# Hybrid decoder block on eight cores: merge and output projection by halves, rows times their factor rows ahead of the root, and the first head's best eight picks turned into row numbers first

## The chip, the cores and the metric

The kernel runs on the 8 cores of one Trainium2 chip. Each core takes every eighth token as its own (128 of 1024) and computes the result rows of these tokens alone; no core waits for another. The metric is the device time of the slowest core, in microseconds (us).

## The reference

One layer (D = 1024, T = 1024) conditioned on a vector c, cut here to what the change touches:

```
ada = silu(c) @ w_ada + b_ada             # shift1, scale1, gate1, shift2, scale2, gate2
h   = rmsnorm(x, g_pre_mix) * (1 + scale1) + shift1
y_sb = stick_breaking_attention(...) @ w_up_sb      # 8 heads
y_sa = sparse_top256_attention(...) @ w_up_sa       # 8 heads
y   = (sigmoid(gate_sb) * y_sb + sigmoid(gate_sa) * y_sa) @ w_out
x   = x + gate1 * rmsnorm(y, g_post_mix)
h   = rmsnorm(x, g_pre_ffn) * (1 + scale2) + shift2
s   = (h @ w_query) . sub_keys            # PEER: 8 heads, 2 sides of 128 keys
                                          # best 16 of each side, 16 x 16 sums, best 16 of them
y   = sum over 8 x 16 picks of softmax * gelu(h . expert_in[e]) * expert_out[e]
x   = x + gate2 * rmsnorm(y, g_post_ffn)
```

rmsnorm(y, g) is y / sqrt(mean(y^2) + eps) * g.

## The kernel before, in words

Everything is written out by hand with semaphores; each engine runs its own list in the order of the code, and no scheduler moves anything. All data is float32, and a 128x512 tile fills one PSUM bank.

**Until about 372 us on the slowest core:** ada columns, input projections for all tokens, the indexer's scores, the best 256 keys and both attentions.

**Merge.** TensorE multiplies the two attention outputs by their up weights: `up(0)` into banks 0 and 1, `up(1)` into banks 4 and 5 (L562, 32 records in all). VectorE multiplies each result by its sigmoid gate over 1024 columns (L1031, L1034) and adds them (L1036). TensorE meanwhile sums a row of ada over the partitions (`sum_parts(0, 2)`, L553), then waits for the whole sum, turns it in eight transposes (L573), ScalarE copies 1024 columns to SBUF (L787), and the output projection starts (L581, two chunks of weights, each into both halves of y in banks 0 and 1).

**First norm.** ScalarE squares each half of y with a sum (L793), adds eps (L796) and takes the root (L797). VectorE then takes the reciprocal (L1042), and for each half multiplies y by the reciprocal and the factor row gate1 * g (L1045, from PSUM) and adds x (L1047). The same helper `root_mean_square` gives the second norm over x, after which h2 is formed (L1056, L1058). The end of the kernel repeats the first norm for the result of PEER (L1137 to L1141).

**PEER.** `scores(c)` (L612, L305, L622) gives the key scores of head c; scores(0) and scores(1) run at once, the others after four picks of each head. `route(c)` on VectorE finds the best 16 of each side, the 256 sums and their best 16 (L1066 to L1078), turns the positions into expert numbers by eight operations over 16x16 tables (L1096 to L1106) and counts up `eid_ready`. GpSimd gathers one expert for each of the 128 tokens in one indirect DMA (L1195): 128 rows of 8 KB, input and output vector together, 1 MB; 128 of these gathers follow one another, over ten row buffers. For each pick VectorE forms the dot product (L1127), ScalarE the gelu (L832), VectorE a diagonal (L1119), and TensorE adds diagonal times row (L634); this frees the buffer.

**The weight ring.** SyncE loads weights in 2 MB chunks into three ring buffers; a chunk is issued when the one three before it is used up (`chunk_done`). The four chunks of w_query have numbers 18 to 21. Number 21, the last, is issued when the products of scores(1) are done (`qp_done` 2), and is needed first by scores(6).

## Time and profile before

| | |
|---|---|
| runs, us | 852.52, 851.73, 846.76; median 851.73 |
| span of the profiled execution, us | 852.8 on core 3, the slowest; 817.3 to 852.8 over the cores |
| TensorE, VectorE, ScalarE, GpSimd busy | 677.7, 521.9, 164.0, 188.8 us |
| moved by DMA | 206.08 MB, mean 242 GB/s |
| indirect DMA | 53.9% of the 16 engines' span |
| chain that ended last | TensorE 49%, DMA 30%, VectorE 14%, issue 4% |

No time beside the span is listed for the profiled execution itself. Its span is 0.3 us above the highest run and 1.1 us above the median, so nothing that can be measured lies around the span.

How to read it: the last 420 us are one stream of gathers, and the engines' shares over the whole span say little there. What matters is when this stream starts, whether the DMA engines rest in it, and what follows its end.

### The profile page before, as it was taken

The page shows a single profiled execution, that of the slowest core. Times are in us where ns is not written, and L with a number is a line of the kernel's source. Part 1 is how long each engine was busy: PE and PEld are TensorE (multiplying, and loading weights), DVE is VectorE, ACT ScalarE, POOL GpSimd, SP SyncE. Part 2 cuts the span into 40 slices and gives each one's busy share as a digit, 9 for nine tenths or more (in the row PEclk, how much of TensorE's full clock was granted, in tenths as well). Part 3 has the DMA queues.
Part 4 walks back from the last instruction along what each step waited for, and adds up shares of the span by engine and source line. Part 5 has one row for each costly group of instructions (what it writes and reads, how often), then busy time and mean ns, then how long its engine had stood idle before and what let it go on. Part 6 is the DMA issues. An engine that isn't in the chain of part 4 may idle for free.

```text
span 852.8 us, 6336 instructions; the slowest of 8 cores (817.3 to 852.8 us)
## 1 busy us (share of the span) xinstructions
PE 677.7 (79%) x2052; PEld 340.4 (40%) x2052; DVE 521.9 (61%) x1076; ACT 164.0 (19%) x389; POOL 188.8 (22%) x175
## 2 busy tenths in 40 slices
PE   3888989999999999999716868676687767739765
PEld 3835744444444467654503333242333323313221
DVE  5667773999995134421548566584856749476444
ACT  2043302100001235531212011020200202010001
POOL 1023110000000001200041534425253342625320
PEclk9998998888888999999958998989899898988998
DMA  8999673124213860027389999999999999999993
GB/s 233 317 332 336 211 237 115 50 99 148 98 50 81 288 198 1 1 78 229 138 263 340 335 338 337 334 331 336 338 334 314 337 339 340 332 328 340 336 339 136
DMA packets 28403, 206.08 MB, mean 242 GB/s; under 512 B 3665, under 2 KB 3665, under 8 KB 6865
## 3 DMA queue, kind: packets, MB, share of 16 engines
q0 software_dynamic: 21312, 153.63, 53.9%
q1 hardware_dynamic: 7056, 52.04, 18.8%
q8 instruction: 16, 0.26, 0.1%
q14 instruction: 17, 0.14, 0.0%
q10 hardware_dynamic: 2, 0.02, 0.0%
HBM read 205.14 MB, written 0.52 MB: 241 GB/s over the span
## 4 chain that ended last, share of the span: by engine, by line
PE 49%; DMA 30%; DVE 14%; issue 4%; ACT 2%; POOL 2%; SPq 0%; DVEq 0%; ACTq 0%
PE ps L634 13%; DMA kv_room<-in_experts,eid 11%; PE ps L370 8%; PE ps L441 8%; DMA h_room<-in_experts,eid 7%; DMA ada_room<-in_experts,eid 5%; PE ps L336 4%; DMA ring<-in_w_ada_cols 3%; DMA ring<-in_w_small 2%; PE ps L581 2%; PE ps L562 2%; PE ps L516 2%; PE ps L499 1%; PE ps L418 1%; PE ps L470 1%
## 5 line engine op out<-in xcount | busy, mean ns | idle before, releaser
L634 PE MATMUL ps<-kv_room,h_room 128*128 128x512 f32 x256 | 127.4, 637 | 43.2 <-DVE h_room L1119 43.2
L634 PE MATMUL ps<-h_room 128*128 128x512 f32 x208 | 109.0, 662 | 62.1 <-DVE h_room L1119 62.1
L1127 DVE CUSTOM_DVE_ANT_0 sig<-kv_room,later 128x1024 f32<-128x1024 f32 x64 | 78.3, 1224 | 67.7 <-DMA kv_room<-in_experts,eid 67.6
L1127 DVE CUSTOM_DVE_ANT_0 sig<-h_room,later 128x1024 f32<-128x1024 f32 x52 | 63.7, 1224 | 67.9 <-DMA h_room<-in_experts,eid 67.8
L1195 POOL DMA_INDIRECT h_room<-in_experts,eid x52 | 61.4, 1181 | 165.3 <-PE ps L634 98.5
L634 PEld LDWEIGHTS ps<-kv_room,h_room 128*128 128x128 f32 x256 | 48.9, 202 | 121.4 <-DVE h_room L1119 73.4
L1195 POOL DMA_INDIRECT kv_room<-in_experts,eid x64 | 74.8, 1169 | 97.3 <-PE ps L634 94.5
L634 PEld LDWEIGHTS ps<-h_room 128*128 128x128 f32 x208 | 40.3, 207 | 126.6 <-DVE h_room L1119 88.3
L832 ACT ACTIVATE h_room<-h_room 128x1 f32<-128x1 f32 x128 | 26.0, 203 | 312.4 <-DVE h_room L1127 312.4
L370 PE MATMUL ps<-h_room,ring 128*128 128x512 f32 x128 | 67.8, 701 | 1.2 <-ACT kv_room L708 0.8
L441 PE MATMUL ps<-ring,h_room 128*128 128x512 f32 x128 | 67.4, 699 | 0.0
L942 DVE SCALAR_TENSOR_TENSOR ada_row<-ada_room,small_sb,ada_row 128x512 f32<-128x512 f32 x64 | 48.1, 752 | 12.9 <-DMA ada_room<-in_w_ada_rest 9.0
L336 PE MATMUL ps<-ring,h_room 128*128 128x512 f32 x112 | 52.5, 625 | 2.9 <-ACT h_room L665 2.4
L370 PEld LDWEIGHTS ps<-h_room,ring 128*128 128x128 f32 x128 | 28.3, 222 | 39.6 <-issue 37.5
L1119 DVE TENSOR_SCALAR h_room<-consts_sb,h_room 128x128 f32<-128x128 f32 x128 | 43.9, 343 | 0.1
L441 PEld LDWEIGHTS ps<-ring,h_room 128*128 128x128 f32 x128 | 28.4, 222 | 38.1 <-issue 38.1
L1150 POOL DMA_DIRECT2D ada_room<-in_w_ada_rest x16 | 8.8, 548 | 152.4 <-DVE ada_row L942 145.2
L634 PE MATMUL ps<-ada_room,h_room 128*128 128x512 f32 x48 | 27.0, 690 | 19.1 <-DVE h_room L1119 19.1
L983 DVE MAX8 small_sb<-work 128x8 f32<-128x1024 f32 x32 | 39.3, 1228 | 1.1
L984 DVE MATCH_REPLACE8 work<-small_sb,work 128x1024 f32<-128x1024 f32 x32 | 38.7, 1208 | 0.0
L396 PE MATMUL ps<-ring,h_room 128*128 128x320 f32 x128 | 36.5, 447 | 0.0
L336 PEld LDWEIGHTS ps<-ring,h_room 128*128 128x128 f32 x112 | 22.0, 200 | 31.0 <-issue 26.9
(206 smaller groups left out, 814.5 us busy)
## 6 DMA issues: line engine op xcount, KB each, us to landing
ada_room<-in_w_ada_rest POOLq DMA_DIRECT2D x16, 1024.0 KB, 6.3
ring<-in_w_gate SPq DMA_DIRECT2D x4, 2048.0 KB, 12.0
ring<-in_w_query SPq DMA_DIRECT2D x4, 2048.0 KB, 9.9
ring<-in_w_ada_cols SPq DMA_DIRECT2D x3, 2048.0 KB, 19.9
h_room<-in_xT SPq DMA_DIRECT2D x16, 256.0 KB, 18.4
ring<-in_w_up SPq DMA_DIRECT2D x2, 2048.0 KB, 10.9
ring<-in_w_out SPq DMA_DIRECT2D x2, 2048.0 KB, 9.7
ring<-in_w_ada_cols SPq DMA_DIRECT2D x2, 1024.0 KB, 12.5
```

Of the source, the lines that this page charges most:

```text
L336: last = pe.matmul(bank(dst_bank), h_own(k), w[:, k, :], start=(k == 0), stop=(k == KC - 1))
L370: last = pe.matmul(bank(KSB_BANK[j] + half), w[:, k, j * P:(j + 1) * P], hT[:, k, half * HALF:(half + 1) * HALF], start=(k == 0), stop=(k ...
L396: last = pe.matmul(ps[:, SMALL_BANK[t % 3], 0:SMALL], hT[:, k, t * P:(t + 1) * P], w_s[:, k, :], start=(k == 0), stop=(k == KC - 1))
L441: last = pe.matmul(bank(4 + t % 4), hT[:, k, t * P:(t + 1) * P], w[:, k, :], start=(k == 0), stop=(k == KC - 1))
L634: last = pe.matmul(bank(half), diag[j % DIAGS], rows[j % ROWBUFS][:, D + half * HALF:D + (half + 1) * HALF], start=(j == 0), stop=(j == NP ...
L832: act.activation(gelus[:, j:j + 1], dots[:, j:j + 1], ACT.Gelu).then_inc(sem("gelu_done"), 1)
L942: ins = dve.scalar_tensor_tensor(block_cols, w, silu_c[:, j % 2 * 4 + k:j % 2 * 4 + k + 1], block_cols, ALU.mult, ALU.add)
L983: order(dve.max(top8, work[:]))
L984: order(dve.match_replace(work[:], top8, work[:], TAKEN))
L1119: dve.tensor_scalar(diag[j % DIAGS], ident, gelus[:, j:j + 1], gates[:, j:j + 1], ALU.mult, ALU.mult).then_inc(sem("diag_done"), 1)
L1127: dve.tensor_tensor_reduce(prod[j % 2], rows[j % ROWBUFS][:, 0:D], h2, 1.0, 0.0, ALU.mult, ALU.add, dots[:, j:j + 1]).then_inc(sem("dot_do ...
L1195: pool.indirect_dma_start(rows[j % ROWBUFS], None, I["experts"], bass.IndirectOffsetOnAxis(ap=eid[:, j:j + 1], axis=0)).then_inc(sem(f"row ...
```

## The change

Four pieces, with the same mathematics:

1. The merge is done in halves of 512 columns: `up` counts up after each half (`up_half_done`), VectorE multiplies and adds by halves, TensorE turns half 0, then sums the ada row, then turns half 1; ScalarE copies by halves, and the output projection's first chunk (which needs only half 0) may start once the turned half 0 is there.
2. First norm and last norm: y times its factor row is formed ahead of the root (`scale_y`), by halves, each after ScalarE's square of this half (`y_squared`); after the root one operation for each half multiplies by the reciprocal and adds x.
3. Head 0 only: once the first eight of the 256 sums are found, their positions are turned into expert numbers (`pick_rows(c, 0, 8)`), and the second eight are searched and turned later.
4. GpSimd waits for `eid_ready` before gathers 0, 8, 16, 32 and so on.

```diff
-                               (C_GATE, 4, "gate_done"), (C_UP, 2, "up_done"), (C_OUT, 1, "out_first_done")):
+                               (C_GATE, 4, "gate_done"), (C_OUT, 1, "out_first_done")):
+        if C_UP <= i < C_UP + 2:
+            return sem("up_half_done"), 2 * (i - C_UP + 1)
...
             up(1, oT_sa, 4)
-            sum_parts(0, 2)
-            pe.wait_ge(sem("merged_ready"), 1)
-            for k in range(KC):
-                last = pe.transpose(ps[:, 6 + k // 4, k % 4 * P:(k % 4 + 1) * P], t_sb[:, k * P:(k + 1) * P], ident)
-            last.then_inc(sem("mergedT_done"), 1)
-            pe.wait_ge(sem("mergedT_ready"), 1)
+            for half in range(2):
+                pe.wait_ge(sem("merged_ready"), half + 1)
+                transpose4(6 + half, in_halves(t_sb)[half]).then_inc(sem("mergedT_done"), 1)
+                if half == 0:
+                    sum_parts(0, 2)
             for n in range(2):
+                pe.wait_ge(sem("mergedT_ready"), n + 1)
...
-            act.wait_ge(sem("mergedT_done"), 1)
-            act.copy(mergedT, two(6)).then_inc(sem("mergedT_ready"), 1)
+            for half in range(2):
+                act.wait_ge(sem("mergedT_done"), half + 1)
+                act.copy(in_halves(mergedT)[half], bank(6 + half)).then_inc(sem("mergedT_ready"), 1)
...
+                    if n != 1:
+                        act.nop().then_inc(sem("y_squared"), 1)
...
+            def scale_y(scaled, part, before):
+                for half in range(2):
+                    dve.wait_ge(sem("y_squared"), before + half + 1)
+                    order(dve.tensor_tensor(in_halves(scaled)[half], bank(half), in_halves(part)[half], ALU.mult))
+            scale_y(y1, part_of(0), 0)
             dve.wait_ge(sem("root_ready"), 1)
             order(dve.reciprocal(norm[0][:, 4:5], norm[0][:, 3:4]))
...
-                order(dve.scalar_tensor_tensor(in_halves(y1)[half], bank(half), norm[0][:, 4:5], in_halves(part_of(0))[half],
-                                               ALU.mult, ALU.mult))
-                dve.tensor_tensor(in_halves(x_own[:])[half], in_halves(x_own[:])[half], in_halves(y1)[half],
-                                  ALU.add).then_inc(sem("x1_ready"), 1)
+                dve.scalar_tensor_tensor(in_halves(x_own[:])[half], in_halves(y1)[half], norm[0][:, 4:5],
+                                         in_halves(x_own[:])[half], ALU.mult, ALU.add).then_inc(sem("x1_ready"), 1)
...
+                order(dve.max(topv[:, 0, 0:8], grid))
+                order(dve.max_index(topp_v[:, 0, 0:8], topv[:, 0, 0:8], grid))
+                if c == 0:
+                    pick_rows(c, 0, PK // 2)
+                order(dve.match_replace(rest, topv[:, 0, 0:8], grid, TAKEN))
...
+                if c == 0:
+                    pick_rows(c, PK // 2, PK // 2)
+                else:
+                    pick_rows(c, 0, PK)
...
-                if j % (HPC * PK) == 0:
-                    pool.wait_ge(sem("eid_ready"), j // (HPC * PK) + 1)
+                if j == 0:
+                    pool.wait_ge(sem("eid_ready"), 1)
+                elif j == PK // 2 or j % PK == 0:
+                    pool.wait_ge(sem("eid_ready"), j // PK + (2 if j >= PK // 2 else 1))
```

`pick_rows(c, first, n)` is the old run of two bit operations, a cast, six table operations and the final one, over n picks instead of 16 (128 elements instead of 256 for n = 8).

TensorE between the last up product and the output projection, before (L562 up, L553 sum of the ada row, L573 transposes, L581 output projection):

```order
L562 MATMUL ps<-ring,kv_room 128x512 [waits ring_in0,oT_sa_ready]
L562 MATMUL ps<-ring,kv_room 128x512 x7
L553 MATMUL ps<-ada_row,consts_sb 128x512 [waits ada_summed]
L553 MATMUL ps<-ada_row,consts_sb 128x512
L573 MATMUL ps<-consts_sb,kv_room 128x128 [waits merged_ready]
L573 MATMUL ps<-consts_sb,kv_room 128x128 x7
L581 MATMUL ps<-ring,kv_room 128x512 [waits ring_in1,mergedT_ready]
```

and in the changed kernel (L564 up, L307 transposes, L555 sum, L583 output projection):

```order
L564 MATMUL ps<-ring,kv_room 128x512 [waits ring_in0,oT_sa_ready]
L564 MATMUL ps<-ring,kv_room 128x512 x7
L307 MATMUL ps<-consts_sb,kv_room 128x128 [waits merged_ready]
L307 MATMUL ps<-consts_sb,kv_room 128x128 x3
L555 MATMUL ps<-ada_row,consts_sb 128x512 [waits ada_summed]
L555 MATMUL ps<-ada_row,consts_sb 128x512
L307 MATMUL ps<-consts_sb,kv_room 128x128 [waits merged_ready]
L307 MATMUL ps<-consts_sb,kv_room 128x128 x3
L583 MATMUL ps<-ring,kv_room 128x512 [waits ring_in1,mergedT_ready]
```

The sum of the ada row moved from ahead of all transposes to between the two halves of them.

VectorE at the first norm, from the factor row to x1, before:

```order
L1039 TENSOR_TENSOR ada_row<-ps,ada_room 128x1024 [waits ada_row_done,g_rows_in]
L1042 RECIPROCAL small_sb<-small_sb 128x1 [waits root_ready,ada_row_ready]
L1045 SCALAR_TENSOR_TENSOR kv_room<-ps,small_sb,ada_row 128x512 [waits x_own_in,dve_order]
L1047 TENSOR_TENSOR x_own<-x_own,kv_room 128x512 [waits dve_order]
L1045 SCALAR_TENSOR_TENSOR kv_room<-ps,small_sb,ada_row 128x512
```

and in the changed kernel (L1053 is y times its factor row, L1060 the one operation after the root):

```order
L1047 TENSOR_TENSOR ada_row<-ps,ada_room 128x1024 [waits ada_row_done,g_rows_in]
L1053 TENSOR_TENSOR kv_room<-ps,ada_row 128x512 [waits y_squared,ada_row_ready]
L1053 TENSOR_TENSOR kv_room<-ps,ada_row 128x512 [waits y_squared,dve_order]
L1057 RECIPROCAL small_sb<-small_sb 128x1 [waits root_ready,dve_order]
L1060 SCALAR_TENSOR_TENSOR x_own<-kv_room,small_sb,x_own 128x512 [waits x_own_in,dve_order]
L1060 SCALAR_TENSOR_TENSOR x_own<-kv_room,small_sb,x_own 128x512
```

The reciprocal now stands behind two products, and only two operations follow it instead of four.

VectorE in route(0) of the changed kernel, from the first eight of the 256 sums on (L1125 positions of the first eight, L1128 to L1130 the second eight, L1111 the expert numbers):

```order
L1125 MAX_INDEX topp<-q_room 128x8 [waits dve_order]
L1101 TENSOR_SCALAR part<-topp 128x8 [waits dve_order]
L1102 TENSOR_SCALAR part<-topp 128x8
L1103 CAST q_room<-part 128x2x8 [waits dve_order]
L1106 TENSOR_TENSOR q_room<-q_room,consts_sb 128x128 [waits dve_order]
...
L1111 SCALAR_TENSOR_TENSOR eid<-q_room 128x8 [waits dve_order]
L1128 MATCH_REPLACE q_room<-q_room 128x256
L1129 MAX q_room<-q_room 128x8 [waits dve_order]
L1130 MAX_INDEX topp<-q_room 128x8 [waits dve_order]
L1133 TENSOR_TENSOR q_room<-q_room 128x16 [waits dve_order]
```

The search for the second eight moved behind the expert numbers of the first eight.

## Rows read from the trace of the kernel before

**Rows 1.** Spans of the cores: us from first to last instruction, mean granted TensorE clock.
```profile
core 2: 850.5 us, clock 0.917
core 3: 852.8 us, clock 0.913
```

**Rows 2.** Windows of core 3: engines' busy us (count), then PEclk, DMA share, GB/s.
```profile
428.00:434.50 6.50, 0.00 (x0) 0.00 (x0) 4.53 (x17) 2.95 (x4) 1.50 (x2) 0.54 0.97 323
434.50:435.50 1.00, 0.00 (x0) 0.00 (x0) 0.00 (x0) 0.00 (x0) 0.73 (x2) 0.50 0.01 0
435.50:838.50 403.00, 282.07 (x632) 119.11 (x632) 251.87 (x658) 51.74 (x165) 150.35 (x126) 0.92 0.99 333
```

**Rows 3.** Timeline of TensorE, v_sb projection: on core 0, then on core 3.
```profile
188.53 55.10 PE L441 MATMUL ps<-ring,h_room 128*128 128x512 f32 x128
...
205.19 67.39 PE L441 MATMUL ps<-ring,h_room 128*128 128x512 f32 x128
```

**Rows 4.** Timeline of TensorE on core 3 at the merge: start, length, [idle before, releaser].
```profile
372.55 14.00 PE L562 MATMUL ps<-ring,kv_room 128*128 128x512 f32 x32
386.39 1.88 PE L553 MATMUL ps<-ada_row,consts_sb 128*128 128x512 f32 x4
389.12 1.09 PE L573 MATMUL ps<-consts_sb,kv_room 128*128 128x128 f32 x8 [0.86 <-DVE kv_room L1036]
391.32 14.00 PE L581 MATMUL ps<-ring,kv_room 128*128 128x512 f32 x32 [1.10 <-ACT kv_room L787]
```

**Rows 5.** Chain that ended last, first norm of core 3: start, length, what.
```profile
405.42 0.70 ACT kv_room L793 x2
...
406.53 0.17 DVE small_sb L1042
406.73 0.76 DVE kv_room L1045
407.51 0.69 DVE x_own L1047
...
409.69 0.73 ACT kv_room L793 x2
```

**Rows 6.** Same chain, from the first eight sums of route(0) to the first gather.
```profile
427.43 0.50 DVE q_room L1074 x2
...
429.53 0.44 DVE q_room L1101
...
432.27 0.19 DVE eid L1106
...
432.73 1.00 POOL h_room L1195
```

**Rows 7.** VectorE by shape, 372 to 433 us: a 128-element operation, mean ns.
```profile
L1076 DVE MAX8 q_room<-q_room 128x8 f32<-128x128 f32 x2 | 0.5, 286 | 0.0
```

**Rows 8.** Timeline of SyncE's queue, 424 to 430 us: the last w_query chunk.
```profile
425.72 0.33 SPq L267 DMA_DIRECT2D ring<-in_w_query  x1
```

**Rows 9.** Chain that ended last, the last norm of core 3.
```profile
846.22 0.70 ACT sig L793 x2
...
847.46 0.76 DVE sig L1139
...
849.63 0.69 DVE x_own L1141
```

**Rows 10.** Timeline of TensorE: output projection of core 0, then scores(0) of core 3.
```profile
363.27 15.70 PE L581 MATMUL ps<-ring,kv_room 128*128 128x512 f32 x32 [1.10 <-ACT kv_room L787]
...
414.80 5.30 PE L612 MATMUL ps<-ring,causal 128*128 128x256 f32 x16
```

**Rows 11.** Timelines of GpSimd and VectorE: an issue in route(1), one beside a product.
```profile
455.04 0.94 POOL L1195 DMA_INDIRECT h_room<-in_experts,eid  x1 [1.77 <-PE ps L634]
...
583.46 1.23 DVE L1127 CUSTOM_DVE_ANT_0 sig<-kv_room,later 128x1024 f32<-128x1024 f32 x1 [2.20 <-DMA kv_room<-in_experts,eid]
...
583.57 1.92 POOL L1195 DMA_INDIRECT h_room<-in_experts,eid  x1 [1.77 <-PE ps L634]
```

More of the change, by code:

```diff
@@ L563, in up @@
                                          start=(k == 0), stop=(k == 3))
-                last.then_inc(sem("up_done"), 1)
+                    last.then_inc(sem("up_half_done"), 1)
             pe.wait_ge(sem("oT_sb_ready"), 1)
@@ L1040, in _ @@
             dve.wait_ge(sem("ada_row_ready"), 1)
+            def scale_y(scaled, part, before):
+                for half in range(2):
+                    dve.wait_ge(sem("y_squared"), before + half + 1)
+                    order(dve.tensor_tensor(in_halves(scaled)[half], bank(half), in_halves(part)[half], ALU.mult))
+            scale_y(y1, part_of(0), 0)
             dve.wait_ge(sem("root_ready"), 1)
@@ L1080, in best16, with pick_rows @@
                     order.wait()
+            square = [P, HPC, PK, PK]
+            def pick_rows(c, first, n):
+                at = slice(first, first + n)
+                box = [P, HPC, n, PK]
+                order.mark(dve.tensor_scalar(part_v[:, 0, :, at], topp_v[:, :, at], 4, None, ALU.logical_shift_right))
+                order(dve.tensor_scalar(part_v[:, 1, :, at], topp_v[:, :, at], 15, None, ALU.bitwise_and))
+                order(dve.tensor_copy(partf[:, :, :, at], part_v[:, :, :, at]))
+                for b, dst in ((0, e1), (1, e2)):
+                    order(dve.tensor_tensor(hot[:, :, at, :], partf[:, b, :, at].unsqueeze(3).broadcast_to(box),
+                                            consts["iota16"].unsqueeze(1).unsqueeze(1).broadcast_to(box), ALU.is_equal))
+                    order(dve.tensor_tensor(hot[:, :, at, :], hot[:, :, at, :],
+                                            idxf[:, :, b, :].unsqueeze(2).broadcast_to(box), ALU.mult))
+                    order(dve.tensor_reduce(dst[:, :, at], hot[:, :, at, :], AX.X, ALU.add))
+                dve.scalar_tensor_tensor(eid[:, c * HPC * PK + first:c * HPC * PK + first + n].rearrange("p (h k) -> p h k", h=HPC),
+                                         e1[:, :, at], float(NK), e2[:, :, at], ALU.mult, ALU.add).then_inc(sem("eid_ready"), 1)
             def route(c):
@@ L1134, in _ @@
             weigh(NPICK - 1)
+            scale_y(prod[1], part_of(3), 2)
             dve.wait_ge(sem("root_ready"), 3)
```

39 lines of the change are left out of this document (15 added, 24 removed).

## The prediction

> **What bounds the kernel now.** I read the spans of the cores first [rows 1]: cores 3 and 2 end at 852.8 and 850.5 us, while the lowest core of the execution ends at 817.3. The time is that of a slow pair, so every number below is taken from core 3. Where the pair loses its time is seen in one group of 128 matmuls that all cores run alike [rows 3]: 55.10 us on core 0, 67.39 us on core 3, a factor of 1.22. The pair runs slower there, long before anything that the change touches. This offset stays, unless it differs from execution to execution, which is the main uncertainty of the number.
>
> Next, the windows of the last part [rows 2]. From 435.5 to 838.5 us the 16 DMA engines are busy 0.99 of the time at 333 GB/s, while TensorE is busy 282 of 403 us and VectorE 252. 128 gathers of 1.05 MB are 134 MB, and 134 MB in 403 us are these 333 GB/s, so one gather costs 403 / 128 = 3.15 us. The stream of gathers is bound by the DMA engines from its first byte to its last, and no faster engine inside it would shorten it. The kernel's end is: start of the stream, plus 403 us, plus the tail of some 14 us. So the change can act in three ways only: an earlier start, a rest of the DMA engines that is filled, a shorter tail.
>
> The same windows show what stands in front of the stream. The engines are busy from 428.0 to 434.5 us with another transfer, then rest for 1.0 us, then the gathers begin. The transfer is the last 2 MB chunk of w_query: SyncE issues it at 425.72 [rows 8], its bytes move 2.3 us later, and 2.1 MB at 323 GB/s fill these 6.5 us. The first gather is issued at 432.73 [rows 6], and its bytes move 2.8 us later. That rest of 1.0 us is all that an earlier first gather can win by itself. What starts that chunk is the product of scores(1) on TensorE, so work ahead of h2 pulls chunk and gathers together, and work inside route(0) pulls the gathers alone.
>
> **Piece 1, the merge.** Before, from the last up product's slot to the output projection: 391.32 − 386.39 = 4.93 us [rows 4], made of VectorE's last product and sum over 1024 columns, eight transposes (1.09) and ScalarE's copy (its wait is the 1.10 idle); the ada row's sum (1.88) lay beside VectorE's work. Now half 0 of the merge is done while TensorE still works on half 1 of `up(1)` (3.5 us a half: 14.00 / 4), for it takes a product and a sum of 512 columns, 0.69 each [rows 5]. TensorE goes on with four transposes (0.55), the ada row's sum (1.88), now on the path, and four transposes (0.55): 2.98 us. VectorE's second half is ready 2 × 0.69 plus some 0.1 after the last up product, about 1.5 us, before the 2.4 at which TensorE asks for it. ScalarE's copy of half 0 (half of 1024 columns) lies beside the ada row's sum, that of half 1 beside the 7 us of the first output chunk. Saved: 4.93 − 2.98 = **1.95 us**. The bounds: 1.0, if each of the new handshakes (two waits more on each engine) costs 0.3 rather than the 0.04 between instructions of a chain, and 2.3, if transposes and sum run into one another by 0.35. What is late next is TensorE itself. SyncE sees the second up count at the same product as before, so the ring's chunks 17 and 18 do not move back.
>
> **Piece 2, the first norm.** Before: reciprocal at 406.53, then 0.76 and 0.69 for half 0, so x of half 0 is there at 408.20, and half 1's square starts at 409.69 [rows 5]. Now ScalarE's second square ends at 406.11 (405.42 + 0.70); VectorE then multiplies half 1 by its factor row (0.69 to 0.76, half 0 was done while ScalarE waited), takes the reciprocal (0.17) and writes x of half 0 with one operation of 0.76: 406.15 + 0.72 + 0.04 + 0.17 + 0.04 + 0.76 = 407.9, and half 1 0.67 later. ScalarE starts 0.3 us earlier and is then the limit: its square, sum and small step of half 0 take 1.09 (405.42 is followed by such a chain too), so its second square starts at 409.0 instead of 409.69. Saved: **0.7 us**. The root is not on the path any more, since it ends while VectorE multiplies. Bounds: 0.3 (only the start of the first square moves) and 1.4 (all that VectorE is relieved of after half 1). The added NOPs cost ScalarE some 0.03 us each; they are in the range. Behind it h2, its transposes and scores(0) and scores(1) follow unchanged, so the last w_query chunk is issued 1.95 + 0.7 = 2.65 us earlier, and so is everything behind it.
>
> **Piece 3, the first eight picks.** Before, 427.43 to 432.73 = 5.30 us lie between the first eight positions and the first gather [rows 6]. Now: bit operations and cast about 0.5 us, as from their first to 429.53; six table operations of 128 elements at 0.286 [rows 7] with 0.035 between, 1.93; the expert numbers and the way to GpSimd, 432.27 to 432.73, 0.46. Together 2.9: the first gather is issued **2.4 us** earlier against route(0)'s own start. But only 1.0 us of it [rows 2] is worth anything: with both shifts the w_query chunk moves its bytes from 425.35 to 431.85, and the gathers' bytes could come from 430.5, so they queue with or behind the chunk for the same 16 engines. Work for the engines is conserved: chunk and stream now follow without a rest, and the stream ends 1.0 us earlier. Value taken: **1.0 us**; bounds 0 and 2.4 (two queues together moving more than one).
>
> What it adds to VectorE is ten operations, none ahead of the first gather. The second eight's numbers come three operations of 0.5, one of 0.2 and 2.6 us of table work later, 4.3 us after the first; GpSimd asks for them after eight issues of 1.0 + 0.27, 10 us, and the DMA engines have eight gathers, 25 us, to work on. The gates are ready some 4.5 us after the first issue, the first row can land 2.8 + 3.15 us after it at the earliest. So the new wait on GpSimd and the longer route(0) cost nothing; if that cover were gone they would cost up to 4.3 us. Routes 1 to 7 keep their operations.
>
> One row speaks against this piece. The first issue took 1.00 us with VectorE idle [rows 6], but another 1.92 us where a product with two inputs in SBUF had just begun [rows 11], and now the first issues run beside VectorE's search and table operations. If only the first issue's 0.9 us counts, it lies in the 1.35 us of overlap with the w_query chunk and the sum keeps its 1.0; the later ones, at 1.92 + 0.27, are still shorter than the 3.15 us of a gather. But if the operations, with 0.035 us between them, kept GpSimd out for all 4.3 us, the gathers' bytes would start at 434.8, 2.95 us after the chunk's end. That is the second rival below. The issue inside route(1), among the same kind of operations, took 0.94 [rows 11], so I take no loss. The Trainium skill, page "SBUF — State Buffer", section "Who interferes with whom", states that two SBUF inputs on VectorE contend with GpSimd's reads, and that whoever issues first holds the port pair for the whole instruction. By that rule the second rival's time would be the forecast; the row of 1.92 agrees with it, that of 0.94 shows no such wait.
>
> **Piece 4, the last norm.** From the end of the second square to the end of the last addition: 846.92 to 850.32, 3.40 us [rows 9]. Now a product (0.69 to 0.76), reciprocal 0.17 and two operations of 0.76 and 0.67, with 0.04 between: 2.4. Saved: **1.0 us**, all of it on the path; bounds 0.7 and 1.2.
>
> **The sum.** 1.95 + 0.7 + 1.0 + 1.0 = 4.65 us. The profiled span of 852.8 becomes 848.15. That execution stands 1.1 us above the median of 851.73; against the median the forecast is **847.1 us**. The bounds of the pieces give gains from 2.0 to 7.3 us.
>
> **A term left at zero: TensorE's clock.** Sixteen records of scores(0) took 5.30 us [rows 10], where half the columns of the output projection's records, 14.00 / 32 / 2 × 16, would make 3.5: the granted clock was at the lower level, 1.2 GHz, in part of them, after TensorE had waited for h2. The output projection took 14.00 on core 3 but 15.70 on core 0, behind the same wait for the merge [rows 4, 10]. Both waits get shorter, and where the clock falls shifts. Each is worth 1.7 us in either direction; I take zero and put it in the range.
>
> **The rivals.**
> *The clock falls at the merge.* The output projection loses the 1.7 us of core 0, and the two queues eat the 1.0: 4.65 − 2.7 gives 2.0 us, 849.8. For it speaks core 0's 15.70, against it that TensorE now rests less there.
> *GpSimd is kept out* while VectorE finishes route(0): 4.65 − 2.95 gives 1.7 us, 850.0. For it speaks the 1.92, against it the 0.94 [rows 11].
> *More than the sum.* The two queues together move more than one (323 GB/s for the chunk, 333 for the gathers, so little room) and scores(0) keeps the higher clock: 4.65 + 1.4 + 1.7 = 7.75, 844.0. If the pair's slow stretch is also as in the lowest run (846.76, 5.0 below the median), 839 to 842.
> *Slower than before: the pair's slow clock reaches the merge.* The factor 1.22 [rows 3] then holds for up and output projection, 28.0 us of matmuls [rows 4]: + 6.2 us, which gives 853.3. It decides from 21 of these 28 us on. The trace before shows 14.00 for both; but TensorE now has less rest between them. Held through both attentions too, 100 us more, it would cost over 20 us.
> *The change does nothing for the stream.* If it were held by something else than its start, pieces 1 to 3 would not show: 850.7. The share of 0.99 speaks against it.
>
> **How the numbers follow.** Forecast 0.62, clock at the merge 0.09, GpSimd kept out 0.08, more 0.12, slower than before 0.06, no effect but the tail 0.03. About 1% (8.5 us) is what a measurement of this kernel can tell from no change; the three runs shown span 5.8 us by themselves. The forecast's gain is 0.55%. Faster by over 1% needs 843.2 or less: the larger gain together with a low run, 0.13. Slower by over 1%, 860.2, needs the slow clock far outside the merge: 0.04. Within 1%: 0.83. The range is 841.5 to 851.5: from the larger gain with part of a low run to a gain near zero.
>
> **What the changed profile would show.** The output projection starts 3.0 us after the last up product's slot, not 4.9. The second square of x follows the second square of y by 3.6 us, not 4.3. The last w_query chunk and the first gather are issued 4.6 us apart instead of 7.0, and the DMA engines no longer rest between them. The stream still takes 403 us. After the last square 2.4 us of VectorE remain. It is wrong if the stream itself gets longer or shorter by over 2 us, if the rest of 1 us stays, or if the pair's slow stretch differs.

## The result, and the profile after

The changed kernel takes 843.66 us (median of 11 runs) where the kernel before takes 848.67 beside it (11 runs). The ratio is 0.9919, with an interval of 0.9894 to 0.9943: 0.81% faster, some 6.9 us, between 4.8 and 9.0. The two medians stand only 5.0 us apart, because one of the eleven runs of the changed kernel (867.88 us) fell in a slower state that a program on eight cores has in some executions; the ratio compares the other runs, whose medians, 842.2 and 848.7, are 6.5 us apart. The time is lower than the 847.1 us forecast, inside the range, and within 1% of no change.

The page of the changed kernel (line of the span; busy time, share and count of instructions; shares of the chain that ended last), then spans of its cores:

```profile
span 843.1 us, 6360 instructions; the slowest of 8 cores (826.6 to 843.1 us)
PE 682.0 (81%) x2052; PEld 344.1 (41%) x2052; DVE 524.4 (62%) x1089; ACT 164.8 (20%) x390; POOL 188.0 (22%) x175
PE 54%; DMA 28%; DVE 11%; issue 3%; ACT 2%; POOL 1%; SPq 0%; DVEq 0%; ACTq 0%
...
core 2: 843.1 us, clock 0.906
core 3: 842.5 us, clock 0.891
core 4: 842.9 us, clock 0.885
```

Four cores now end within a microsecond (core 5 at 842.2), where before the pair of cores 2 and 3 stood alone [rows 1]. All below is read on core 2 unless said otherwise.

TensorE at the merge and up to scores(0), which answers to [rows 4] and the last line of [rows 10]:

```profile
371.58 14.00 PE L564 MATMUL ps<-ring,kv_room 128*128 128x512 f32 x32
385.42 0.60 PE L307 MATMUL ps<-consts_sb,kv_room 128*128 128x128 f32 x4
385.85 1.88 PE L555 MATMUL ps<-ada_row,consts_sb 128*128 128x512 f32 x4
387.57 0.60 PE L307 MATMUL ps<-consts_sb,kv_room 128*128 128x128 f32 x4
388.01 13.90 PE L583 MATMUL ps<-ring,kv_room 128*128 128x512 f32 x32
...
410.80 4.77 PE L614 MATMUL ps<-ring,causal 128*128 128x256 f32 x16
```

No row has an idle time ahead of it between 371.58 and the output projection's end. From the last up product's slot to the output projection it is 388.01 − 385.42 = 2.59 us, before 4.93; from the first up product (of `up(0)`; the 32 records are those of both up projections) to the output projection 16.43, before 18.77.

The chain that ended last, at the first norm (compare [rows 5]):

```profile
402.01 0.70 ACT kv_room L796 x2
...
402.84 0.70 DVE kv_room L1053
...
403.56 0.17 DVE small_sb L1057
...
403.76 0.76 DVE x_own L1060
...
405.63 0.73 ACT kv_room L796 x2
...
406.78 0.17 DVE small_sb L1065
```

The second square of x follows that of y by 3.62 us, before 4.27. The reciprocal behind it (L1065) follows the square by 1.15 us; before it was 1.50.

SyncE's queue (the last w_query chunk), then the chain and GpSimd's timeline at the first picks, which answer to [rows 8] and [rows 6]:

```profile
421.19 0.33 SPq L269 DMA_DIRECT2D ring<-in_w_query  x1
...
422.36 0.51 DVE topp L1125 x2
...
425.33 0.18 DVE eid L1111
...
425.78 1.00 POOL L1227 DMA_INDIRECT h_room<-in_experts,eid  x1 [58.58 <-DVE eid L1111]
427.09 0.97 POOL L1227 DMA_INDIRECT h_room<-in_experts,eid  x1 [0.31 <-issue]
```

Chunk and first gather are issued 4.59 us apart, before 7.01. GpSimd's second issue, with VectorE in the search for the second eight, took 0.97 us.

Windows of core 2 (busy us and count for PE, PEld, DVE, ACT, POOL, then granted clock, DMA share, GB/s), which answer to [rows 2]:

```profile
422.00:429.00 7.00, 0.78 (x5) 0.52 (x4) 6.35 (x27) 3.53 (x5) 2.61 (x3) 0.84 0.95 281
429.00:430.00 1.00, 0.00 (x0) 0.00 (x0) 0.86 (x6) 0.00 (x0) 0.69 (x2) 0.50 0.84 262
430.00:831.00 401.00, 280.11 (x633) 118.86 (x634) 252.96 (x661) 51.93 (x166) 148.53 (x125) 0.92 0.98 335
```

The rest of the DMA engines between chunk and stream is gone: 0.84 busy where [rows 2] had 0.01.

The chain at the last norm (compare [rows 9]):

```profile
837.23 0.70 ACT sig L796 x2
...
838.07 0.70 DVE sig L1053
...
838.79 0.17 DVE small_sb L1169
...
838.99 0.75 DVE x_own L1171
```

A second operation of the last line's kind follows; both together end 1.41 us after 838.99, at 840.40. That is 3.17 us after the start of the second square, before 4.10.

**Where the two profiled executions differ.** Slowest core against slowest core, cut at the same events (a gather counts as landed with its 144 packets; the end is the last instruction):

| stretch | before, core 3 | after, core 2 | difference |
|---|---|---|---|
| start to up(0) | 372.55 | 371.58 | −0.97 |
| up(0) to output projection | 18.77 | 16.43 | −2.34 |
| output projection to transposes of h2 | 21.60 | 20.50 | −1.10 |
| those to first gather's issue | 19.81 | 17.27 | −2.54 |
| issue to 12 gathers landed | 42.45 | 42.56 | +0.11 |
| the other 116 gathers | 365.22 | 362.97 | −2.25 |
| last gather's bytes to the end | 12.44 | 11.78 | −0.66 |

Five of these the change can touch, and they make 6.5 us. The first row and the 2.25 of the stream are the question for the experiments: the stream was to stay as long as it was. The slow stretch of the slowest pair [rows 3] is alike in both: the 128 matmuls took 67.39 us on core 3 before and 67.33 on core 2 after.

### The profile page after: what moved, and what is told of

The parts are those of the page before. It is cut to its first block, busy times and chain, and to the rows that moved or that the text cites. A ratio compares the mean times of both kernels' runs of the same rounds, so it can differ in the third digit from the quotient of the medians.

```text
span 843.1 us, 6360 instructions; the slowest of 8 cores (826.6 to 843.1 us)
## 1 busy us (share of the span) xinstructions
PE 682.0 (81%) x2052; PEld 344.1 (41%) x2052; DVE 524.4 (62%) x1089; ACT 164.8 (20%) x390; POOL 188.0 (22%) x175
## 4 chain that ended last, share of the span: by engine, by line
PE 54%; DMA 28%; DVE 11%; issue 3%; ACT 2%; POOL 1%; SPq 0%; DVEq 0%; ACTq 0%
PE ps L636 13%; DMA kv_room<-in_experts,eid 11%; PE ps L372 8%; PE ps L443 8%; DMA h_room<-in_experts,eid 7%; PE ps L338 5%; DMA ada_room<-in_experts,eid 5%; PE ps L398 5%; DMA ring<-in_w_ada_cols 3%; DMA ring<-in_w_qsb 2%; PE ps L564 2%; PE ps L583 2%; PE ps L518 2%; PE ps L501 1%; PE ps L420 1%
## 5 line engine op out<-in xcount | busy, mean ns | idle before, releaser
L636 PE MATMUL ps<-h_room 128*128 128x512 f32 x208 | 106.9, 652 | 57.4 <-DVE h_room L1150 57.4
L443 PE MATMUL ps<-ring,h_room 128*128 128x512 f32 x128 | 67.3, 699 | 0.0
L338 PE MATMUL ps<-ring,h_room 128*128 128x512 f32 x112 | 55.6, 656 | 4.0 <-DMA ring<-in_w_qix 3.0
L398 PE MATMUL ps<-ring,h_room 128*128 128x320 f32 x128 | 42.5, 502 | 0.0
```

The costliest lines, as they stand in the source:

```text
L338: last = pe.matmul(bank(dst_bank), h_own(k), w[:, k, :], start=(k == 0), stop=(k == KC - 1))
L398: last = pe.matmul(ps[:, SMALL_BANK[t % 3], 0:SMALL], hT[:, k, t * P:(t + 1) * P], w_s[:, k, :], start=(k == 0), stop=(k == KC - 1))
L443: last = pe.matmul(bank(4 + t % 4), hT[:, k, t * P:(t + 1) * P], w[:, k, :], start=(k == 0), stop=(k == KC - 1))
L636: last = pe.matmul(bank(half), diag[j % DIAGS], rows[j % ROWBUFS][:, D + half * HALF:D + (half + 1) * HALF], start=(j == 0), stop=(j == NP ...
```

## The experiments

### Each piece alone

The theory was that the pieces act one after the other on one path, so that their gains add up; the rival, that one of them makes the others worthless (the gathers' stream as the common bound). Each kernel is the changed one with the code of before put back in the other places. These four share one chip, on which the kernel before takes 840.28 us.

`merge_only`: the first and last norm, `pick_rows` and GpSimd's waits as before.

```diff
-            scale_y(y1, part_of(0), 0)
...
-                if c == 0:
-                    pick_rows(c, 0, PK // 2)
```

> The kernel before with the merge by halves alone. In the changed kernel's trace the output projection started 16.43 us after the first up product, before 18.77: 2.34 us less. Theory (TensorE's own list is the limit there: four transposes, the ada row's sum, four transposes, 2.6 us): the same 16.4 us here, the rest of the way to the first gather as before, so the time 2.3 us (0.3%) below the kernel before. Rival (the gain needs the other pieces, or is given back at the norm): 18.8 us or a first gather no earlier than 60.2 us after the first up product.

Measured: 837.47 us, ratio 0.9968 (0.9955 to 0.9980), −0.32%. From `up(0)` to the output projection 17.66 us in the mean of the cores. The matmuls were partly slower there (14.80 us for the 32 records of the up projections on core 2, where 14.00 was seen before), as in the two kernels without this piece on this chip, which needed 19.71 and 19.74: 2.1 us less.

`norms_only`: `up`, merge and transposes, and the picks as before.

```diff
-            for half in range(2):
-                pe.wait_ge(sem("merged_ready"), half + 1)
-                transpose4(6 + half, in_halves(t_sb)[half]).then_inc(sem("mergedT_done"), 1)
-                if half == 0:
-                    sum_parts(0, 2)
+            sum_parts(0, 2)
+            pe.wait_ge(sem("merged_ready"), 1)
...
-                if c == 0:
-                    pick_rows(c, 0, PK // 2)
```

> The kernel before with y times its factor row ahead of the root alone, at the first and the last norm. Theory: from the start of the output projection to the first transpose of h2 20.5 us instead of 21.6 (1.1 less), and from the last gather's end to the end of the span 11.8 us instead of 12.45 (0.65 less); together 1.7 us (0.2%). Rival (1.1 at the first norm came with the merge's shift of the clock, not from the norm): 21.6 us stays and only the tail gains.

Measured: 837.93 us, ratio 0.9974 (0.9957 to 0.9991), −0.26%. The second squares of y and x stand 3.63 us apart on all cores, where `merge_only` and `picks_only` have 4.27, and the stretch behind the last gather is 11.61 us on most, where those two have 12.45. The 20.5 us that were expected from the output projection to the transposes of h2 did not come, since TensorE's stretches were longer on this chip: 22.12 in the mean of the cores, against 22.73 in `merge_only` and 22.76 in `picks_only`.

`picks_only`: merge and both norms as before, only `pick_rows` in two steps.

> The kernel before with the first eight picks turned into row numbers first, alone. The first gather is issued 4.6 us after the last w_query chunk instead of 7.0. Theory A (the DMA engines' work is conserved, so only their rest and their slow start behind the chunk are filled): from the issue of the chunk to the end of the last gather 1.4 to 2.0 us less than before (413.1 us there as a mean over the cores), a gain of 0.2%. Theory B (as the changed kernel's profile read: 4.2 us less, 408.9): 4 us less here too, a gain of 0.5%. Theory C (the prediction's): 1.0 less.

Measured: 838.41 us, ratio 0.9975 (0.9960 to 0.9990), −0.25%. Chunk and first gather 4.59 us apart on every core. From the chunk's issue to the last gather's bytes it is 408.97 us in the mean of the cores. Against the first trace of the kernel before (413.1) that would be theory B; but `merge_only`, `norms_only` and `no_picks`, which have the old picks and ran on the same chip, need 410.2, 409.7 and 410.2. Beside these it is 1.1 us less, and theory C, the prediction's 1.0, comes nearest; theory A's 1.4 is not far enough off to be ruled out.

`no_picks`: the changed kernel without the third piece.

```diff
-                if c == 0:
-                    pick_rows(c, 0, PK // 2)
...
-                if c == 0:
-                    pick_rows(c, PK // 2, PK // 2)
-                else:
-                    pick_rows(c, 0, PK)
+                pick_rows(c, 0, PK)
```

> The changed kernel with merge and norms kept and the picks put back as before. If the early picks are worth 1.4 to 2 us (A), this is 1.4 to 2 us slower than the changed kernel and 4.0 us (0.5%) faster than the kernel before; issue of the chunk to the end of the last gather again 413 us. If the stream of gathers itself got faster by some 2.5 us from anything in merge or norms, it does so here too: 410.5 us. If that was a difference between executions, it appears at random in these four kernels.

Measured: 836.00 us, ratio 0.9953 (0.9937 to 0.9969), −0.47%.

What follows: −0.32, −0.26 and −0.25% make −0.83%, and all together gave −0.81% (beside other runs of the kernel before, at 848.67 us). Each piece alone is clear of no change, and within the uncertainty, some 3 us for this comparison, they add up: the rival, one bound that hides the others, falls. In microseconds 2.7, 2.2 and 2.1, each with some 1.2 us of uncertainty.

**A pause that was in no sum.** Two pieces that should not touch it both shorten the wait for the reciprocal of the second norm. VectorE in `before_again` (core 3), then in `merge_only` (core 2), whose norms are word for word the old ones:

```profile
400.94 1.22 DVE L1050 SCALAR_TENSOR_TENSOR ada_row<-ps,ada_room 128x1024 f32<-128x1024 f32 x1
402.63 0.16 DVE L1052 RECIPROCAL small_sb<-small_sb 128x1 f32<-128x1 f32 x1 [0.47 <-ACT small_sb L797]
...
391.32 1.22 DVE L1056 SCALAR_TENSOR_TENSOR ada_row<-ps,ada_room 128x1024 f32<-128x1024 f32 x1
392.65 0.16 DVE L1058 RECIPROCAL small_sb<-small_sb 128x1 f32<-128x1 f32 x1
```

From the product to the reciprocal 1.69 us, and 1.33. The square to reciprocal time is 1.51 on all 8 cores of both executions of before and of `picks_only`, and 1.15 on all 8 of `merge_only`, `norms_only`, `no_picks` and the changed kernel. It goes once, with the merge or with the norms. The chain of before lists 0.40 us there as "issue", waiting for nothing that the profile shows. It is there in the three executions in which VectorE's instructions up to this place are the old ones, and gone in those in which some were added ahead of it; what makes it was not found.

### The chunk in front of the stream

By the prediction the gathers stand behind the last w_query chunk, so the picks win only a rest. Theory: take the chunk out of the way and the picks win their whole 2.4 us. Rival: the gathers' own start costs that time, whatever lies before it.

`no_chunk` leaves out the load of the last 2 MB of w_query (heads 6 and 7 are computed with the weights of heads 0 and 1).

```diff
-            for n in range(4):
+            for n in range(3):
                 chunk(C_QUERY + n, I["w_query"][n])
...
-                ring_wait(pe, C_QUERY + n)
+                if n < 3:
+                    ring_wait(pe, C_QUERY + n)
```

> The changed kernel without the load of the last w_query chunk: heads 6 and 7 use the weights of heads 0 and 1 that lie in the ring, so this leaves out 2 MB and picks other experts for two heads. Theory (the early picks are worth 2.4 us, of which the chunk takes 0.7 to 1): first gather to 12 x 144 packets 41.0 to 41.4 us instead of 42.3, the time 1 us (0.1%) below the changed kernel. Rival (the first issues are slower because VectorE works beside them, the chunk does not matter): 42.3 us stays.

`no_chunk_no_picks` is that kernel with the picks as before.

> The same without the chunk's load and with the picks put back as before. Theory: the first gather is issued 2.4 us later against h2 than in no_chunk, and as both have 41.0 to 41.4 us from it to 12 x 144 packets, the time is 2.4 us (0.3%) above no_chunk; against no_picks, where the chunk ends before the first gather, nothing changes. Rival (the chunk costs something even when it is over before the gathers begin): below no_picks by up to 1 us.

Measured: 840.79 us, ratio 0.9911 (0.9882 to 0.9941), and 841.91 us (5 runs, no ratio). The times are too few and too wide to tell the theories apart. The traces do: 12 gathers have landed 40.95 and 41.01 us after the first issue, with and without the early picks, against 42.1 to 42.4 in the changed kernel. The first issue itself comes 2.42 us earlier (15.70 instead of 18.12 us behind the h2 transposes, where scores(0) had the full clock). So without the chunk nothing of the 2.42 is lost. From the first issue to the last gather's bytes it is 402.90 and 402.94 us without the chunk. Behind the chunk it is 404.1 to 404.5 with the early picks (three traces) and 402.7 to 403.2 with the old ones (four traces, the first of the kernel before, 406.1, left out). So the chunk takes some 1.3 us of the 2.42, and some 1.1 are left. The theory holds, and the rival of `no_chunk` falls. The rival of `no_chunk_no_picks` holds in part: 12 gathers took 41.01 us there and 41.25 to 41.56 in the five traces with chunk and old picks, so the chunk costs 0.2 to 0.5 us up to there even when it is over before the gathers begin. Both kernels give a different result for heads 6 and 7, so they stand for the time alone.

`late_chunk` holds the chunk back until 20 gathers have been used.

```diff
             for n in range(4):
+                if n == 3:
+                    sp.wait_ge(sem("y_done"), 20)
                 chunk(C_QUERY + n, I["w_query"][n])
```

> The changed kernel; SyncE waits for y_done 20 before it issues the last w_query chunk, so the chunk is in the middle of the stream of gathers and the engines rest between chunk 20 and the first gather. Theory (the DMA engines' work is conserved; a transfer costs its 6.3 us wherever the engines have no rest): first gather to eleven and a bit gathers' worth of packets (12 x 144) 41.0 to 41.4 us instead of 42.3, the remaining packets 6.3 us more (368.3 instead of 362.1), the time 5 us (0.6%) above the changed kernel, so again near the kernel before. Rival (a chunk beside gathers is hidden, two queues together move more than one): no more than 1 us above the changed kernel.

Measured: 846.63 us, ratio 0.9980 (0.9955 to 1.0005), 0.6% behind the changed kernel's 0.9919, each beside its own runs of the kernel before. The first 12 gathers need 40.83 us after the first issue, the other 116 now 367.67 instead of some 362: the chunk's 2.1 MB are paid for inside the stream, 5.6 us, and 1.3 to 1.5 come back at its start. The DMA engines have no room in the stream.

`early_chunk` puts the same bytes where the engines rest, into the buffers of the ada row and of the queries, as soon as h2 is made.

```diff
+            sp.wait_ge(sem("h2_ready"), 2)
+            sp.wait_ge(sem("ada_row_done"), 4)
+            sp.dma_start(ada_row[:, 0:3 * D], I["w_query"][3][:, 0:3 * D]).then_inc(sem("last_query_in"), 16)
+            sp.dma_start(q_room[:, 2 * D:3 * D], I["w_query"][3][:, 3 * D:4 * D]).then_inc(sem("last_query_in"), 16)
```

> The changed kernel, with the last w_query chunk loaded into columns of ada_row and q_room that are free once h2 is formed, not into the ring: SyncE issues it when h2_ready is 2 and ada_row_done is 4, some 8 us earlier, when the DMA engines rest. Nothing is left out. Theory: the engines are through with it before the first gather; first gather to 12 x 144 packets 41.0 to 41.4 us instead of 42.3, as in no_chunk, and the time 1 us (0.1%) below the changed kernel, 8 us (0.9%) below the kernel before. Rival (the chunk beside scores(0) and scores(1) or chunk 20 delays these): from h2 to the first gather over 17.4 us at full clock.

SyncE's queue, GpSimd's timeline and the windows of core 3:

```profile
404.17 0.33 SPq L297 DMA_DIRECT2D ada_row<-in_w_query  x1
404.54 0.43 SPq L298 DMA_DIRECT2D q_room<-in_w_query  x1
...
418.52 1.00 POOL L1236 DMA_INDIRECT h_room<-in_experts,eid  x1 [57.03 <-DVE eid L1120]
...
404.00:413.00 9.00, 7.82 (x39) 6.51 (x40) 3.31 (x14) 1.80 (x5) 0.00 (x0) 1.00 0.68 235
413.00:420.00 7.00, 2.05 (x11) 1.16 (x9) 6.41 (x29) 2.54 (x5) 1.21 (x2) 0.93 0.00 0
```

The chunk is in before 413 and the engines are empty when the first gather is issued at 418.52. Measured: 838.61 us, ratio 0.9889 (0.9867 to 0.9910); 12 gathers landed 40.90 us after the first issue, the other 116 took 361.56. The rival falls: from the h2 transposes to the first gather it is 15.70 us. The traces say 1.2 to 1.5 us less than in the two executions of the changed kernel for the start of the stream, and the ratio is 0.3% lower, with intervals that overlap. Part of that is the clock: in this execution scores(0) took 3.62 us on all eight cores, in the first one of the changed kernel on two.

### The same kernels again

What was open: is the stream of the changed kernel really shorter by 2 us, or was that one execution? And does `early_chunk` beat the changed kernel side by side?

> The kernel before once more, for its trace on the chip of this call. In the traces so far the part of the stream from 12 x 144 packets after the first gather to its end took 364.5 us (mean over the cores) in the first profile of the kernel before, 362.1 in the changed kernel and 361.5 to 362.3 in the variants, with or without each piece. Theory (this belongs to the chip or the execution, not to the change): 361.5 to 362.5 us here. Rival (the kernel before has it always, the change takes it away): 364 to 365.

> The changed kernel once more, on the same chip and in the same rounds as early_chunk_again and early_pairs, since these differ by 1 to 2 us. Against the kernel before 0.991 to 0.993; first gather to 12 x 144 packets 42.3 us, tail 11.6 to 11.9.

> early_chunk once more. Its first run was 0.9889 of the kernel before, 2.5 us below the changed kernel's ratio, where its trace accounts for 1.4 (first gather to 12 x 144 packets 40.9 instead of 42.3). Theory: 1.4 us (0.17%) below after_again. Rival (scores(0) at full clock on all eight cores, as in its first trace, comes with the earlier load): again 15.70 us from h2's first transpose to the first gather on all cores, and 2.5 us below after_again.

Measured on one chip, where the kernel before takes 847.85 us: `before_again`, a single run, 852.24; `after_again` 840.52, ratio 0.9913 (0.9898 to 0.9928); `early_chunk_again` 838.75, 0.9895 (0.9881 to 0.9909). By the times alone the second question stays open, since the two intervals overlap. By the traces `early_chunk_again` has 12 gathers landed 41.04 us after the first issue, `after_again` 42.08: 1.0 us less. The rival falls too: scores(0) took 3.62 us on three of the eight cores, on the others 4.4 to 5.3.

Windows of the stream, in `before_again` on core 3, then in `after_again` on core 2:

```profile
426.50:826.50 400.00, 279.79 (x634) 118.68 (x635) 253.00 (x660) 52.15 (x166) 149.92 (x126) 0.92 0.98 336
...
425.00:825.00 400.00, 282.18 (x634) 119.35 (x635) 253.46 (x665) 51.94 (x166) 147.11 (x125) 0.91 0.99 336
```

The kernel before moves 336 GB/s too. Its last 116 gathers took 361.41 us in the mean of the cores, those of `after_again` 361.98, and every other kernel with the chunk in front 361.5 to 362.3. The 364.5 of the first execution of before was that execution's. What is left is half a microsecond: the three kernels with the early picks behind the chunk need 362.0 to 362.3 for these 116 gathers, the four others 361.4 to 361.9.

`early_pairs` adds one thing to `early_chunk`: the two sides of the eight picks are turned in one operation of 256 elements each, three operations instead of six.

```diff
+                if n == PK // 2:
...
+                    order(dve.tensor_tensor(both, partf[:, :, 0, at].unsqueeze(3).broadcast_to(pair),
+                                            consts["iota16"].unsqueeze(1).unsqueeze(1).broadcast_to(pair), ALU.is_equal))
+                    order(dve.tensor_tensor(both, both, idxf[:, 0].unsqueeze(2).broadcast_to(pair), ALU.mult))
+                    order(dve.tensor_reduce(e12[:, :, at], both, AX.X, ALU.add))
```

> early_chunk, and for the two groups of eight picks of head 0 the two sides' table operations are done as one of 256 elements: three operations instead of six. Theory: six of 0.29 + 0.035 become three of 0.43 + 0.035, so the first gather is issued 0.55 us earlier after h2, 15.15 us at full clock instead of 15.70, and with the chunk out of the way all of it reaches the end: the time 0.5 us below early_chunk_again, too little for the runs to tell, so the trace decides.

The chain of its core 2 at these operations:

```profile
413.60 0.43 DVE q_room L1118
...
414.06 0.43 DVE q_room L1120
...
414.52 0.43 DVE q_room L1121
...
415.42 1.00 POOL h_room L1245
```

Three times 0.43 us and a gap stand where there were six times 0.30. From the h2 transposes to the first gather it is 15.13 us where scores(0) had the full clock, 15.70 in `early_chunk`. Measured: 838.00 us, ratio 0.9889 (0.9875 to 0.9903): 1.1% faster than before, the same ratio as in the first run of `early_chunk`, and 2.5 us below the changed kernel on the same chip. Its step from `early_chunk` (0.75 us) is inside the uncertainty of the times; the 0.57 us stands in the trace alone.

## Why the prediction was right, and where it missed

The time lies inside the range, and every piece had the sign that was forecast. The sum was too small, 4.65 us for some 6.9: the merge was sized too small, and a pause and the clock in scores(0) stood at nothing.

| term | forecast | measured in the traces |
|---|---|---|
| merge | 1.95 | 2.34 |
| first norm, between the squares | 0.7 | 0.65 |
| pause behind the square | none | 0.35 |
| early picks | 1.0 | 1.6 at the twelfth gather, 1.0 at the last |
| last norm | 1.0 | 0.83 |
| clock in scores(0) | 0 | some 0.9 |
| sum | 4.65 | 6.1 |

**Merge.** The mechanism and the order came out as told, and so did what is late next: TensorE, without a gap. The size was off because three busy spans were added (0.55, 1.88, 0.55). Busy spans of matmuls in a row overlap; from start to start they take 0.43, 1.72 and 0.44, which is 2.59 and not 2.98. That was the upper bound of the term (2.3), for the reason named there.

**First norm.** The squares stand where they were put: 3.62 us apart, forecast 3.6. The missing part is the pause above.

**Early picks.** The size held where it counts, the way there did not. From the chunk's issue to the last gather's bytes the mean of the cores is 408.7 to 409.0 us in the three traces with the early picks, and 409.3 to 410.2 in four of the five with the old ones (413.1 in the first of before): 1.0 us less. At the twelfth gather the gain is 1.6 us, and the 116 others take half a microsecond more. The rest between the chunk's last and the gathers' first bytes, 0.7 us on core 3 of before, was 1.2 us in the mean of the 40 cores with the old picks.

The sentence "that rest of 1.0 us is all that an earlier first gather can win" was read from core 3 alone, and it takes the chunk's rate for the most that the engines can move. The rate is not fixed, and the two cores of a pair (0 and 1, 2 and 3, and so on) fare differently. With the old picks, 12 gathers have landed 40.1 to 41.0 us after the first issue on the core of the pair that issues its first gather first, and 41.9 to 42.6 on the other, in all 20 pairs of five traces (each core's time counted from its own first instruction). With the new picks behind the chunk it is 41.6 to 43.1 on both. Counted from the chunk's issue, the picks win 0.8 us on the first core of a pair (47.46 to 46.64) and 2.4 on the second (49.11 to 46.75), whose first gathers were slow at their old place already. The slowest core was the second of its pair in the traces of both kernels. Windows of `before_again` after the first gather's issue, on core 3 (first of its pair, issue at 424.15), then on core 2 (second, issue at 428.11):

```profile
429.00:432.00 3.00, 0.00 (x0) 0.00 (x0) 1.08 (x1) 0.00 (x0) 2.39 (x3) 0.50 0.99 412
432.00:436.00 4.00, 1.16 (x2) 0.64 (x3) 1.72 (x6) 0.41 (x2) 3.19 (x4) 0.50 1.04 403
...
433.00:436.00 3.00, 0.00 (x0) 0.00 (x0) 0.70 (x1) 0.00 (x0) 2.22 (x3) 0.50 1.01 314
436.00:440.00 4.00, 0.00 (x0) 0.00 (x0) 1.38 (x3) 0.20 (x1) 3.21 (x3) 0.50 0.96 293
```

Both have busy engines, 0.96 to 1.04, and one moves 403 to 412 GB/s, the other 293 to 314. So a busy share of 1 did not fix the rate at 333 GB/s. The prediction's "so little room" for two queues together was wrong as well for these first microseconds. The Trainium skill, page "Perfetto Trace Analysis", section "Roofline", gives each core 358 GB/s when both of a pair draw, and up to some 435 when one draws alone. The two windows and the stream's 336 agree with that. That a core is fast here while its neighbour draws little fits the order within all 20 pairs, and within the 24 pairs of the six traces without the chunk in front, where the first of the pair has 12 gathers landed after 39.1 to 40.6 us and the second after 41.6 to 42.4. No run moved one core of a pair alone, so it stays an argument.

**Last norm.** VectorE's part is 0.93 us shorter, as forecast. The stretch from the last gather's bytes to the end is shorter by 0.83 us (12.45 to 11.62 on most cores); the other 0.1 goes at the stores of the two halves, which are now ready 0.66 us apart, where it was 1.38.

**The clock.** Left at zero with ±1.7. The 16 records of scores(0) took 4.4 to 5.7 us on all 16 cores of the two executions of before. At full clock throughout they take 3.62 us, as on core 3 of the changed kernel:

```profile
411.67 3.62 PE L614 MATMUL ps<-ring,causal 128*128 128x256 f32 x16
```

That is the case on 2 cores of the changed kernel's first execution and on 6 of `after_again`, 8 of 16 together; on 5 of 8 in `norms_only` and in `no_picks`, on 1 in `merge_only`, on 3 in `picks_only`. With the first norm's piece that is 10 of 16 cores of one chip, without it 4 of 16; over all 14 traces it is 52 of 80 cores with the piece and 4 of 32 without. So the full clock comes more often where TensorE waits less for h2. From the h2 transposes to the first gather's issue the mean of 16 cores fell from 19.78 to 16.44 us, and 3.34 less the 2.42 of the picks is the 0.9 of the table. The forecast had this gain only in a rival of its own ("more than the sum", 844.0, which is also the median that came); some 0.9 of its 1.7 us belonged into the sum.

**The rivals.** "GpSimd is kept out" fell: the issues beside VectorE's table operations took 0.94 to 1.00 us, and in the changed kernel's trace all 153 issues beside other VectorE operations than the products took 0.93 to 1.00, while those beside products took up to 1.99. "The change does nothing for the stream" fell by the additive pieces. "The clock falls at the merge" did not come: the output projection took 15.70 us on 4 of the 16 cores of the two executions of before and on none of the 16 of the changed kernel. "The pair's slow clock reaches the merge" did come, on cores 4 and 5 of the changed kernel. Core 4:

```profile
365.90 15.81 PE L564 MATMUL ps<-ring,kv_room 128*128 128x512 f32 x32
...
384.69 16.98 PE L583 MATMUL ps<-ring,kv_room 128*128 128x512 f32 x32
```

Its granted clock was 0.81 from 385 to 401 us, while cores 6 and 7 had 1.00. Against 14.00 and 13.90 on core 2 it cost 4.9 us there. It did not set the time, since this pair had come to the merge 5.7 us before core 2, but it ended only 0.2 us ahead of it. Cores 0, 1, 4 and 5 of `before_again` have it too (20.5 to 20.7 us from `up(0)` to the output projection, 18.77 on the others), so the change is not what brings it.

**The signs of being wrong.** One of them was there: the prediction called itself wrong if the stream changed by over 2 us, and in the first two traces its last 116 gathers differ by 2.25. By the later traces this belonged to the one execution of before, and the change itself makes them half a microsecond longer.

**What stays open.** The 6.1 us of the traces and the 6.9 of the times agree within an uncertainty of 2 us, so a further term of 1 to 2 us could hide. What the pause of 0.36 us is was not settled. Nor was the reason why the chunk's first bytes are late on some cores, but the traces show on which ones (in the last section).

## What to carry to other kernels

Do not size an earlier issue by the rest of the DMA engines on one core alone: look at how many gathers have landed at a fixed time, on both cores of a pair, and then at the end of the stream, where a part can be given back. Matmuls in a row are added from start to start, not by busy spans. When a stream fills the DMA engines, the place of every other transfer is worth as much as shorter computation: the same 2 MB cost 5.6 us inside the stream, 1.1 to 1.4 right in front of it with the early picks, and nothing that a trace shows while scores(0) and scores(1) were computed.

## What the runs showed of the hardware

- **First bytes.** The same chunk's first bytes come 0.92 to 1.04 us after its issue or 1.21 to 2.42. In the 8 traces with the chunk at its place, exactly one core was late in 26 of 32 pairs (0 and 1, 2 and 3, and so on), both in none. In all 26 the late one had issued its chunk second, 0.7 to 4.0 us after its neighbour (each from its own first instruction), and at 4.0 the bytes were the least late, 1.21 and 1.32. In the six pairs without a late core the two issues were under 0.3 or over 4.2 us apart. It looks as if a load that the neighbour has running delays the first bytes; no run set this up.
- **A busy share that does not tell the rate.** With its DMA engines 0.96 to 1.04 busy, a core moved 293 to 412 GB/s shortly after its first gather, and 333 to 336 over the stream. The core of a pair that gathered first had its 12 gathers landed sooner in all 44 pairs named above.
- **A pause of 0.36 us** in VectorE that waits for nothing shown, on 8 of 8 cores or on none of a kernel, gone when instructions were added ahead of it.
- **A slow clock of one pair.** Cores 4 and 5 of the changed kernel had a granted clock of 0.81 from 385 to 401 us, while cores 6 and 7 of the same die had 1.00.
